# Attention stage: short and long query tiles alternate, the products of a pair stand in the next short tile's four steps, and the last pair is computed plainly

## The chip, the cores and the metric

The kernel runs on one core of a Trainium2 chip, as one launch. The metric is the time of one execution on the device in microseconds; the time of a kernel is the median of its runs. All data is float32. TensorE (PE) multiplies, VectorE (DVE) and ScalarE (ACT) work on vectors, GpSimd (POOL) too, and SyncE (SP) issues most DMAs.

## The reference, cut to what matters

There are two blocks over 2048 tokens of width 1024. The first (attention over a window, two recurrent mixers, output projection) and the projections of the second are not touched. The change is in the last stage, which computes this:

```
s = q . k^T * 64**-0.5, masked to the selected keys (k_sel = 256) of keys 0..t
a = softmax(s) @ v * silu(z_a)                       # 8 heads, 2 key/value heads
g = sigmoid(gates + merge_bias)
y = g[0] * (a @ w_branch_a) + g[1] * (b @ w_branch_b)   # 512 -> 1024, twice
x = x + y @ w_out                                    # 1024 -> 1024
```

The branch inputs b, the gates g, the mask as an additive row ("bias") and the keys and values are there when the stage starts, in SBUF (keys, values) or in device memory (the others).

## The kernel before, in words

**Tiles and steps.** A tile is 128 queries; tile t sees t+1 blocks of 128 keys ("key tiles", so tile 1 has 2 and tile 14 has 15). The 16 tiles are taken in the order of the table `ORDER`, two at a time as a "pair" of places in it. A tile takes 4 steps (`PAIRS_A`), each with one head of either key/value group, so the stage has 64 steps; 8 steps (`BLOCKS_OF`) make a pair. In step s PE computes the scores of step s+1 (L2698, in pieces of up to 512 keys), the values product of step s-1 (L2723), and the transposes of step s's probabilities (L2711). DVE adds the bias and takes the maximum (`mask`, L2851), ACT computes the exponentials (L2824) and copies the transposes out of PSUM (L2830).

**Denominators and join.** When a tile is done, at the first step of the next one (c == 0), DVE turns the sums into reciprocals and spreads them (L2911, L2913), PE transposes those (L2731, product "d"), and DVE joins them with the gate and the values product into aT (`join_heads`, L2864 and L2870).

**Dense products.** The two tiles of a pair form the two halves of a 2x2 block product done with 7 products in place of 8 (`HALVES`: 1, 2, 6, 7, 4, 5, 3). There are 7 for branch b (b1 to b7), 7 for branch a (a1 to a7) and 7 for w_out (p1 to p7), 21 for a pair. Products of kind a and b have 16 matmul records each in the profile (L2757), those of kind p 8 records of 512 columns (L2773); in both cases two records are one matmul of the program. The products of a pair are issued during the 8 steps of the next pair by the tables `DENSE_EARLY` and, for the last two pairs, `DENSE_LATE`; the ones of the last pair come after all attention steps. In a step the first named product stands behind the scores' first two pieces, the others are laid between the groups of transposes (`turn_probabilities`, `share`); a group is two pieces of 512 keys, so a tile of up to 4 key tiles has one group in a step and a tile of 14 has four.

**Banks.** A product's result lies in one PSUM bank from `SPARE`. In all steps before the last pair's that is one and the same bank (bank 7), for the d products as well: PE waits in `spare_for` until DVE has taken the product before it (`take`; one operation per product, two for b5, a5 and p5). `DENSE_LATE` uses three banks.

**The other queues.** POOL gates and adds the branch results (L2632, L2638, L2639), forms the sums T and Sy that are the operands of the products 6, 7, 5, 4 and 3 (`moving_sums`, L2613 to L2616; `stationary_sums`, L2622 to L2625) and adds the result to x (L2647), then stores it. The take of p1 waits until all four gated sums of the pair are there. SP loads, in an order written out by hand, the bias and queries, z_a, the branch inputs and gates ("rest", 2.5 MB a pair), x, and the weights of the products, 1 MB at a time, into a ring of 5 buffers (`fetch_weights`).

## Time and profile before

| | us |
|---|---|
| median of 3 runs | 3582.37 (3580.89 to 3587.21) |
| the profiled execution, its own time | 3585.65 |
| its span, first to last instruction | 3583.8 |
| of it the attention stage | from 2713.97 to the end |
| PE busy over the span | 3455.6 |

How it is read: a row of the page or the timeline starts with the time since the span's start and the duration of the merged records; "x16" is the number of records. What stands in brackets is the idle time of the engine before the row and what ended it. PEclk is the TensorE clock granted in a stretch as a share of 2.4 GHz.

### The profile page before, as it was taken

The page shows a single profiled execution, that of the slowest core. Times are in us where ns is not written, and L with a number is a line of the kernel's source. Part 1 is how long each engine was busy: PE and PEld are TensorE (multiplying, and loading weights), DVE is VectorE, ACT ScalarE, POOL GpSimd, SP SyncE. Part 2 cuts the span into 40 slices and gives each one's busy share as a digit, 9 for nine tenths or more (in the row PEclk, how much of TensorE's full clock was granted, in tenths as well). Part 3 has the DMA queues.
Part 4 walks back from the last instruction along what each step waited for, and adds up shares of the span by engine and source line. Part 5 has one row for each costly group of instructions (what it writes and reads, how often), then busy time and mean ns, then how long its engine had stood idle before and what let it go on. Part 6 is the DMA issues. An engine that isn't in the chain of part 4 may idle for free. (4 is left out here: it accounts for less than half of the span.)

```text
span 3583.8 us, 70722 instructions
## 1 busy us (share of the span) xinstructions
PE 3455.6 (96%) x28380; PEld 2676.9 (75%) x28380; DVE 1960.2 (55%) x4848; ACT 1626.6 (45%) x3703; POOL 736.3 (21%) x978
## 2 busy tenths in 40 slices
PE   6999999996999999999999999999998999999998
PEld 5888988885666666668777888777886677677665
DVE  5223333336777777534688788666685444444332
ACT  2222333324444455312677666777763344444310
POOL 0000000004455444310000000111110322223244
PEclk9999999998999999999999999999999999999998
DMA  9111111114122222241111114333335554444675
GB/s 310 61 48 54 54 54 54 54 70 145 71 77 89 90 83 83 75 149 49 50 55 52 53 62 161 114 127 115 103 104 192 208 179 152 174 172 168 216 263 230
DMA packets 180440, 414.21 MB, mean 116 GB/s; under 512 B 38320, under 2 KB 120256, under 8 KB 158272
## 3 DMA queue, kind: packets, MB, share of 16 engines
q1 hardware_dynamic: 171440, 399.89, 31.9%
q0 software_dynamic: 2304, 8.39, 0.6%
q8 instruction: 190, 3.11, 0.4%
q10 hardware_dynamic: 6416, 2.08, 0.2%
q14 instruction: 90, 0.74, 0.1%
HBM read 299.16 MB, written 111.15 MB: 114 GB/s over the span
## 5 line engine op out<-in xcount | busy, mean ns | idle before, releaser
L2830 ACT ACTIVATE at_pT<-at_bank 128x512 f32<-128x512 f32 (+3 forms) x320 | 154.5, 531 | 486.5 <-PE at_bank L2711 486.2
L2048 PEld LDWEIGHTS p_bank<-p_hT,w_in_rest 128*128 128x128 f32 x3072 | 345.4, 192 | 14.0 <-issue 12.4
L2048 PE MATMUL p_bank<-p_hT,w_in_rest 128*128 128x128 f32 x3072 | 349.9, 276 | 1.3 <-DVE p_st L2332 1.3
L325 PE MATMUL p_bank<-p_hT,w_in_rest 128*128 128x128 f32 x2720 | 349.2, 275 | 0.0
L325 PEld LDWEIGHTS p_bank<-p_hT,w_in_rest 128*128 128x128 f32 x2720 | 326.4, 192 | 0.0
L2169 ACT ACTIVATE p_r<-p_acc,p_mid 128x384 f32<-128x384 f32 (+13 forms) x224 | 293.1, 1308 | 60.4 <-DVE p_acc L2359 56.1
L2039 PE MATMUL p_bank<-arena,p_hT 128*128 128x512 f32 (+2 forms) x768 | 242.5, 468 | 1.3 <-ACT p_hT L2163 1.3
L2229 ACT ACTIVATE p_r<-p_bank,ahead_rows 128x512 f32<-128x512 f32 (+3 forms) x304 | 168.1, 635 | 155.6 <-PE p_bank L2142 143.6
L325 PE MATMUL p_bank<-p_hT,arena 128*128 128x128 f32 x1632 | 228.9, 276 | 3.7 <-ACT p_hT L421 2.9
L2347 DVE SCALAR_TENSOR_TENSOR p_acc<-p_r,ahead_rows,p_acc 128x512 f32<-128x512 f32 (+3 forms) x266 | 172.7, 703 | 102.7 <-ACT p_r L2229 100.3
L2130 PE MATMUL p_bank<-p_hTg,arena 128*128 128x256 f32 x1024 | 226.7, 381 | 1.7 <-ACT arena L2191 1.7
L2130 PE MATMUL p_bank<-p_hTg,w_in_rest 128*128 128x256 f32 x1024 | 228.2, 381 | 0.0
L2851 DVE CUSTOM_DVE_ANT_0 at_s<-at_bank,at_bias 128x512 f32<-128x512 f32 (+3 forms) x312 | 173.3, 608 | 99.1 <-PE at_bank L2698 89.5
L2130 PEld LDWEIGHTS p_bank<-p_hTg,w_in_rest 128*128 128x128 f32 x1024 | 192.7, 190 | 42.0 <-issue 15.9
L2130 PEld LDWEIGHTS p_bank<-p_hTg,arena 128*128 128x128 f32 x1024 | 193.2, 190 | 39.6 <-issue 13.2
L325 PEld LDWEIGHTS p_bank<-p_hT,arena 128*128 128x128 f32 x1632 | 204.7, 192 | 7.4 <-issue 4.1
L2039 PEld LDWEIGHTS p_bank<-arena,p_hT 128*128 128x128 f32 x768 | 142.6, 191 | 89.8 <-issue 69.5
L2365 DVE TENSOR_SCALAR_CACHE_REDUCE p_tie<-p_acc,p_mid 128x384 f32<-128x384 f32 (+13 forms) x126 | 186.3, 1479 | 13.9 <-ACT p_mid L2171 9.8
L2711 PEld LDWEIGHTS at_bank<-ident,at_s 128*128 128x128 f32 x1088 | 122.7, 142 | 44.0 <-issue 36.7
L2711 PE MATMUL at_bank<-ident,at_s 128*128 128x128 f32 x1088 | 149.2, 277 | 3.9 <-ACT at_pT L2830 2.9
L2824 ACT ACTIVATE at_s<-at_s,at_nm 128x384 f32<-128x384 f32 (+15 forms) x128 | 152.5, 1200 | 0.8 <-DVEq L2859 0.8
L277 POOL TENSOR_TENSOR arena<-arena 128x1 f32<-128x1 f32 x16 | 3.1, 191 | 722.9 <-ACT p_xn L413 722.9
(468 smaller groups left out, 6614.4 us busy)
## 6 DMA issues: line engine op xcount, KB each, us to landing
arena<-combined SPq DMA_DIRECT2D x112, 1024.0 KB, 4.9
stage<-p_st SPq DMA_DIRECT2D x15, 1856.0 KB, 5.9
arena<-stage SPq DMA_DIRECT2D x15, 1856.0 KB, 7.7
at_rest<-stage SPq DMA_DIRECT2D x16, 1280.0 KB, 9.0
stage<-x_or_pr SPq DMA_DIRECT2D x128, 128.0 KB, 1.8
combined<-p_hT SPq DMA_DIRECT2D x16, 896.0 KB, 4.2
p_ada<-in_ada_w SPq DMA_DIRECT2D x8, 1024.0 KB, 9.4
p_xt<-in_x SPq DMA_DIRECT2D x16, 512.0 KB, 3.3
```

What stands on the lines that cost most here:

```text
L325: last = mm(out, w_in(k, at, at + P), hT[:, k, 1:P + 1], start=(k == 0), stop=(k == KD - 1))
L2039: last = mm(bank[:, 0:width], hTs[:, n % 2, k, :], weights(k, c, c + width), start=(k == 0), stop=(k == KD - 1))
L2048: last = mm(bank[:, m * P:(m + 1) * P], weights(k, c + m * P, c + (m + 1) * P), hTs[:, n % 2, k, :], start=(k == 0), stop=(k == KD - 1))
L2130: last = mm(gate_bank[:, 0:2 * P], weights(k, c, c + P), hTg[:, g % 2, k, :], start=(k == 0), stop=(k == KD - 1))
L2169: ch.link(f(flat(r[:, :, :])[:, 0:L], acc[:, slot.buf_a, 0:L], ACT.Sign, scale=-1.0, bias=m, accum_out=tally[:, 0:1]))
L2229: f(r[:, q, 0:width_], FRONT[q][:, 0:width_], ACT.Relu, scale=wi[:, slot.a, head:head + 1]).then_inc(S["relu_done"], 1)
L2347: last = stt(part, r[:, q, 0:width_], sgn, part, ALU.mult, ALU.add)
L2365: ch.link(ts(tie[:, 0:L], acc[:, slot.buf_b, 0:L], m[:, 0:1], 0.0, ALU.is_ge, ALU.add, accum_out=cnt[:, 0:1]))
L2711: last = tr(TURNED[j % 2][:, e * P:(e + 1) * P], s[:, step % 2, g, at + e * P:at + (e + 1) * P], ident[:, :])
L2824: f(s[:, step % 2, g, 0:w], s[:, step % 2, g, 0:w], ACT.Exp, scale=-1.0, bias=nm[:, n % 2, h:h + 1], accum_out=den[:, n % 2, h:h + 1]).the ...
L2830: f(flat(pT[:, g, at // P:(at + wide) // P, :]), TURNED[j % 2][:, 0:wide], ACT.Copy).then_inc(S["pT_taken"], 1)
L2851: v.tensor_tensor_reduce(out=s[:, step % 2, g, at:at + w], in0=FRONT[front_of(j) + g][:, 0:w], in1=bias_of(n)[:, at:at + w], scale=HEAD ** ...
```

## The change

`ORDER` now alternates short and long tiles (4, 15, 1, 14, 3, 12, 2, 11, 5, 10, 6, 9, 7, 8, 13, 0). The b products of a pair move into its own second tile's steps (`DENSE`, places 4 to 6), and its 7 a and 7 p products into the four steps of the next pair's first tile (places 0 to 3); place 7 has none. The bank stays bank 7 for all of these, and three banks rotate from step 60 on. The product p7 is taken by two dependent DVE operations, p4 by a copy. The last pair (tiles 13 and 0) has plain products: four for b, four for a (`plain_branch`, 32 records each) and four for w_out (`plain_project`, 16 records each), most of them in tile 0's steps and four after them; their weights come straight from the inputs, w_out's into parts of s and pT that are free by then. Its vector work is on DVE and its stores are on SP. The denominators of a tile are now computed in that tile's last step (`denominators`). The cut diff:

```diff
-ORDER = (2, 4, 6, 8, 10, 12, 14, 15, 13, 11, 9, 7, 5, 3, 1, 0)
+ORDER = (4, 15, 1, 14, 3, 12, 2, 11, 5, 10, 6, 9, 7, 8, 13, 0)
...
-LATE_PAIR = PAIRS - 1
-DENSE_EARLY = (("b1", "b2", "b6"), ("b7", "b4", "b5"), ("b3", "a1", "a2"), ("a6", "a7", "a4"), ("a5", "a3", "p1"), ("p2", "p6"), ("p7", "p4"), ("p5", "p3"))
-DENSE_LATE = (("b1", "b6", "b7"), ("b2", "b5", "b4"), ("b3", "a1", "a6"), ("a7", "a2", "a5"), ("a4", "a3", "p1"), ("p2", "p6"), ("p7", "p5"), ("p4", "p3"))
-LATE_BANK = {"d": 0, "1": 0, "2": 0, "6": 1, "7": 2, "5": 1, "4": 2, "3": 1}
+LAST = PAIRS - 1
+FIRST_DENSE = ((), (), (), ("b1", "b2"), ("b6", "b7"), ("b4", "b5"), ("b3",), ())
+DENSE = (("a1", "a2", "a6", "a7"), ("a4", "a5", "a3", "p1"), ("p2", "p4"), ("p6", "p7", "p5", "p3"), ("b1", "b2"), ("b6", "b7"), ("b4", "b5", "b3"), ())
+LAST_DENSE = (("a1", "a2", "a6"), ("a7", "a4", "a5", "a3"), ("p1", "p2", "p4"), ("p6", "p7", "p5", "p3"), ("B00", "B01"), ("A00", "A01"), ("B10", "B11"), ("P00", "P01"))
+END_DENSE = ("A10", "A11", "P10", "P11")
+LATE_STEP = STEPS - PAIRS_A
...
+    if m > LAST:
+        return tuple((name, LAST) for name in END_DENSE)
+    names = (FIRST_DENSE if m == 0 else LAST_DENSE if m == LAST else DENSE)[step % BLOCKS_OF]
+    return tuple((name, m - 1 if name[0] in "ap" else m) for name in names)
...
-                bank = LATE_BANK[name[-1]] if late else 0
+                bank = rotated % 3
+                rotated += step >= LATE_STEP
...
+                def fetch_end_wo():
+                    sp.wait_ge(S["turned"], 2 * blocks_before(LATE_STEP))
+                    sp.wait_ge(S["pv_done"], LATE_STEP)
+                    for h in range(2):
+                        rows = lambda k, w: A["w_out_2"][0][k * P:(k + w) * P, 512 * h:512 * h + 512].rearrange("(k p) n -> p k n", p=P)
+                        for k in (0, 3):
+                            load(f"wo_loaded{h}", s[:, h, k // 3, P:P + 3 * 512].rearrange("p (k n) -> p k n", k=3), rows(k, 3))
+                        load(f"wo_loaded{h}", flat(pT[:, h, 1:9, :]).rearrange("p (k n) -> p k n", k=2), rows(6, 2))
...
+                    if at == (3 if m < LAST else 2) and 1 <= m <= LAST:
+                        fetch_rest(m)
+                    if at == (6 if m < LAST else 5) and 1 <= m <= LAST:
+                        fetch_x(m)
+                    if step == LATE_STEP + 1:
+                        fetch_end_wo()
...
-                            pe.wait_ge(S["aT_ready"], 2 * m + 2)
+                            pe.wait_ge(S["aT_ready"], 2 * m + (2 if q == 3 else 1))
...
+                def plain_branch(name, m):
+                    e, h = int(name[1]), int(name[2])
+                    bank, w = spare_for(name, m), weights_of(name, m)
+                    if name[0] == "B":
+                        pe.wait_ge(S["rest_loaded"], 32 * (m + 1))
+                        src = rest[:, e, 0:512].rearrange("p (k t) -> p k t", t=P)
+                    else:
+                        pe.wait_ge(S["aT_ready"], 2 * m + e + 1)
+                        src = aT[:, e, :, :]
+                    for b in range(4):
+                        for k in range(4):
+                            at = 1024 * (k % 2) + 512 * h + b * P
+                            last = mm(bank[:, b * P:(b + 1) * P], w[k // 2][:, at:at + P], src[:, k, :], start=(k == 0), stop=(k == 3))
+                        if b == 3:
+                            last.then_inc(S["spare_done"], 1)
+                        yield
+
+                def plain_project(name, m):
+                    e, h = int(name[1]), int(name[2])
+                    bank = spare_for(name, m)
+                    pe.wait_ge(S[f"wo_loaded{h}"], 48)
+                    for k in range(8):
+                        pe.wait_ge(S["y_added"], USES.y_place[f"A{e}{k // 4}", m])
+                        last = mm(bank[:, :], y[:, e, k // 4, k % 4 * P:k % 4 * P + P], end_wo(h, k), start=(k == 0), stop=(k == 7))
+                        if k == 7:
+                            last.then_inc(S["spare_done"], 1)
+                        if k % 2:
+                            yield
+
+                def dense(names):
+                    for name, m in names:
+                        yield from {"p": project, "P": plain_project, "A": plain_branch, "B": plain_branch}.get(name[0], branch)(name, m)
+
...
+                    elif q == 7 and kind == "p":
+                        tt(u3, bank, c12, ALU.add).then_inc(S["u3"], 1)
+                        dve.wait_ge(S["u3"], m + 1)
+                        last = tt(c21, u3, c21, ALU.subtract)
...
+                    elif q == 4 and kind == "p":
+                        last = v.tensor_copy(c21, bank)
...
+                def take_plain(name, m):
+                    kind, e, h = name[0], int(name[1]), int(name[2])
+                    bank = SPARE[USES.bank[name, m]][:, :]
+                    dve.wait_ge(S["spare_done"], place[name, m] + 1)
+                    if kind == "B":
+                        dve.wait_ge(S["o_added"], 4 * m)
+                        tt(yb[:, e, h, :], bank, gate("b", e, h), ALU.mult).then_inc(S["spare_taken"], 1)
+                    elif kind == "A":
+                        tt(y[:, e, h, :], bank, gate("a", e, h), ALU.mult).then_inc(S["spare_taken"], 1)
+                        dve.wait_ge(S["spare_taken"], place[name, m] + 1)
+                        tt(y[:, e, h, :], y[:, e, h, :], yb[:, e, h, :], ALU.add).then_inc(S["y_added"], 1)
+                    else:
+                        c = slice(512 * h, 512 * h + 512)
+                        dve.wait_ge(S["x_loaded"], 32 * (m + 1))
+                        tt(o[:, e, c], bank, o[:, e, c], ALU.add).then_inc(S["spare_taken"], 1)
+
...
+                def denominators(n):
+                    dve.wait_ge(S["probs"], 2 * PAIRS_A * (n + 1))
+                    v.reciprocal(rnum[:, :], den[:, n % 2, :]).then_inc(S["rden_small"], 1)
+                    dve.wait_ge(S["rden_small"], n + 1)
+                    v.tensor_copy(rden[:, :, :], spread(rnum[:, :].unsqueeze(2), [P, 8, HEAD])).then_inc(S["rden_ready"], 1)
+
+                for step in range(-1, STEPS + 1):
                     n, c = step // PAIRS_A, step % PAIRS_A
-                    names, m = dense_of(step), step // BLOCKS_OF - 1
-                    turning = c == 0 and 1 <= n <= TILES
-                    if turning:
-                        dve.wait_ge(S["probs"], 2 * step)
-                        v.reciprocal(rnum[:, :], den[:, (n - 1) % 2, :]).then_inc(S["rden_small"], 1)
-                        dve.wait_ge(S["rden_small"], n)
-                        v.tensor_copy(rden[:, :, :], spread(rnum[:, :].unsqueeze(2), [P, 8, HEAD])).then_inc(S["rden_ready"], 1)
+                    names = dense_of(step) if step >= 0 else ()
                     if step + 1 < STEPS:
                         mask(step + 1, 0)
-                    if turning:
+                    if c == 0 and n >= 1:
                         join_heads(n - 1)
-                    for name in names[:1]:
-                        take(name, m)
+                    take_all(names[:1])
                     if step + 1 < STEPS:
                         mask(step + 1, 1)
-                    for name in names[1:]:
-                        take(name, m)
+                    if c == PAIRS_A - 1 and step >= 0:
+                        denominators(n)
+                    take_all(names[1:])
         S.close()
```

Three places in the order of the instructions follow; a row gives the line, the operation, output and operands, and the number of matmuls of the program (two records of the profile each; one for a transpose by ident).

Before, PE, the steps of tile 3 (4 key tiles, place 13 in `ORDER`) with the products a5, a3, p1, p2, p6 on the one bank:

```order
L2757 MATMUL at_bank<-at_T,arena 128x128 x8
L2711 MATMUL at_bank<-ident,at_s 128x128 x8
L2757 MATMUL at_bank<-at_aT,arena 128x128 x8
L2773 MATMUL at_bank<-arena,at_y 128x512 x4
L2698 MATMUL at_bank<-KT,at_qT 128x512 x2
L2773 MATMUL at_bank<-arena,at_y 128x512 x4
L2723 MATMUL at_bank<-at_pT,VC 64x128 x8
L2711 MATMUL at_bank<-ident,at_s 128x128 x8
L2773 MATMUL at_bank<-arena,at_Sy 128x512 x4
```

Now, PE, the first two steps of tile 1 (2 key tiles, place 2), from the d product on, with a1, a2, a6, a7, then a4, a5, a3, p1, on the same one bank:

```order
L2770 MATMUL at_bank<-ident,at_rden 128x128 x4
L2762 MATMUL at_bank<-at_pT,VC 64x128 x32
L2799 MATMUL at_bank<-at_aT,arena 128x128 x8
L2750 MATMUL at_bank<-ident,at_s 128x128 x4
L2799 MATMUL at_bank<-at_aT,arena 128x128 x8
L2799 MATMUL at_bank<-at_T,arena 128x128 x16
L2737 MATMUL at_bank<-KT,at_qT 128x256 x2
L2799 MATMUL at_bank<-at_T,arena 128x128 x8
L2762 MATMUL at_bank<-at_pT,VC 64x128 x4
L2750 MATMUL at_bank<-ident,at_s 128x128 x4
L2799 MATMUL at_bank<-at_T,arena 128x128 x8
L2799 MATMUL at_bank<-at_aT,arena 128x128 x8
```

A step of a short tile held two or three products and holds four now, of which up to three follow each other with no attention work between them ("x16" is a6 and a7).

Now, PE, the same tile's last step, with p6, then p7, p5, p3 in one row, up to the next d product:

```order
L2737 MATMUL at_bank<-KT,at_qT 128x512 x4
L2815 MATMUL at_bank<-arena,at_Sy 128x512 x4
L2762 MATMUL at_bank<-at_pT,VC 64x128 x4
L2737 MATMUL at_bank<-KT,at_qT 128x512 x2
L2737 MATMUL at_bank<-KT,at_qT 128x384 x2
L2750 MATMUL at_bank<-ident,at_s 128x128 x4
L2815 MATMUL at_bank<-arena,at_Sy 128x512 x12
L2737 MATMUL at_bank<-KT,at_qT 128x512 x4
L2770 MATMUL at_bank<-ident,at_rden 128x128 x4
```

Three products of kind p now stand in one piece ("x12"). The third place is the end of PE's program. Before, behind the last attention step:

```order
L2731 MATMUL at_bank<-ident,at_rden 128x128 x4
L2723 MATMUL at_bank<-at_pT,VC 64x128 x2
L2757 MATMUL at_bank<-at_rest,arena 128x128 x8
L2757 MATMUL at_bank<-at_T,arena 128x128 x16
L2757 MATMUL at_bank<-at_rest,arena 128x128 x8
...
L2773 MATMUL at_bank<-arena,at_y 128x512 x8
L2773 MATMUL at_bank<-arena,at_Sy 128x512 x12
```

Now, from the same d product to the last row:

```order
L2770 MATMUL at_bank<-ident,at_rden 128x128 x4
L2762 MATMUL at_bank<-at_pT,VC 64x128 x2
L2832 MATMUL at_bank<-at_aT,arena 128x128 x32
L2843 MATMUL at_bank<-at_s,at_y 128x512 x6
L2843 MATMUL at_bank<-at_pT,at_y 128x512 x2
L2843 MATMUL at_bank<-at_s,at_y 128x512 x6
L2843 MATMUL at_bank<-at_pT,at_y 128x512 x2
```

Behind the last d product stood 21 products and stand four plain ones, which are twice as long each.

## Rows read from the trace of the kernel before

**Rows 1.** The page: span, and the costliest group of ACT in this stage
```profile
span 3583.8 us, 70722 instructions
...
L2830 ACT ACTIVATE at_pT<-at_bank 128x512 f32<-128x512 f32 (+3 forms) x320 | 154.5, 531 | 486.5 <-PE at_bank L2711 486.2
```
**Rows 2.** Stretches of the stage: length, busy PE, PEld, DVE, ACT, POOL, then PEclk, DMA
```profile
2714.00:2729.00 15.00, 14.02 (x92) 8.54 (x92) 6.87 (x27) 10.22 (x26) 2.37 (x4) 0.77 0.87 330
...
2797.00:3181.00 384.00, 378.83 (x3061) 271.65 (x3060) 170.89 (x473) 167.71 (x271) 97.30 (x91) 1.00 0.50 175
3181.00:3396.00 215.00, 209.11 (x1621) 148.94 (x1622) 89.32 (x232) 78.55 (x146) 64.74 (x61) 1.00 0.57 200
...
3512.70:3583.80 71.10, 56.38 (x288) 39.92 (x288) 17.69 (x26) 0.00 (x0) 31.31 (x29) 0.87 0.53 199
sum 869.80, PE 828.06 PEld 587.11 DVE 354.84 ACT 306.87 POOL 258.85; mean PE 103.51 PEld 73.39 DVE 44.35 ACT 38.36 POOL 32.36
```
**Rows 3.** Timeline of PE: d products, which begin a tile's first step
```profile
2729.04 0.66 PE L2731 MATMUL at_bank<-ident,at_rden 128*128 128x128 f32 x4
2750.42 0.66 PE L2731 MATMUL at_bank<-ident,at_rden 128*128 128x128 f32 x4
...
3475.49 0.63 PE L2731 MATMUL at_bank<-ident,at_rden 128*128 128x128 f32 x4 [1.64 <-DVE at_rden L2913]
3512.69 0.63 PE L2731 MATMUL at_bank<-ident,at_rden 128*128 128x128 f32 x4 [1.46 <-DVE at_rden L2913]
```
**Rows 4.** Waits of PE in the stage: total, times, longest
```profile
PE at_bank L2731 <- DVE at_rden L2913: 12.1, 14, 1.6
```
**Rows 5.** Timeline of PE in a step of tile 15
```profile
3084.23 3.71 PE L2723 MATMUL at_bank<-at_pT,VC 128*64 128x128 f32 x64
3087.87 1.99 PE L2698 MATMUL at_bank<-KT,at_qT 64*128 64x512 f32 x8
3089.79 1.09 PE L2711 MATMUL at_bank<-ident,at_s 128*128 128x128 f32 x8
3090.72 1.02 PE L2773 MATMUL at_bank<-arena,at_y 128*128 128x512 f32 x2
```
**Rows 6.** Timeline of PE: products one behind the other on three banks
```profile
3500.03 3.60 PE L2773 MATMUL at_bank<-arena,at_Sy 128*128 128x512 f32 x8
3503.47 3.60 PE L2773 MATMUL at_bank<-arena,at_y 128*128 128x512 f32 x8
...
3519.57 1.95 PE L2757 MATMUL at_bank<-at_rest,arena 128*128 128x128 f32 x16
3521.35 3.74 PE L2757 MATMUL at_bank<-at_T,arena 128*128 128x128 f32 x32
```
**Rows 7.** Timeline of PE: products one behind the other on one bank
```profile
3397.91 2.05 PE L2757 MATMUL at_bank<-at_T,arena 128*128 128x128 f32 x16
...
3401.40 2.05 PE L2757 MATMUL at_bank<-at_aT,arena 128*128 128x128 f32 x16 [0.56 <-DVE at_y L2900]
3404.24 3.70 PE L2773 MATMUL at_bank<-arena,at_y 128*128 128x512 f32 x8 [0.78 <-DVE at_y L2902]
```
**Rows 8.** Timeline of DVE: the take of p5, two operations
```profile
3503.67 0.69 DVE L2899 TENSOR_TENSOR at_yb<-at_bank,at_yb 128x512 f32<-128x512 f32 x1 [3.48 <-PE at_bank L2773]
...
3504.28 0.68 DVE L2900 TENSOR_TENSOR at_yb<-at_bank,at_yb 128x512 f32<-128x512 f32 x1
```
**Rows 9.** Timeline of PE behind two idle times, and the granted clock
```profile
3462.63 3.65 PE L2757 MATMUL at_bank<-at_T,arena 128*128 128x128 f32 x16 [2.24 <-POOL at_T L2616]
...
3476.92 3.36 PE L2757 MATMUL at_bank<-at_T,arena 128*128 128x128 f32 x16
...
3462.00:3466.00 4.00, 3.37 (x16) 3.40 (x16) 0.00 (x0) 0.00 (x0) 0.48 (x1) 0.58 0.63 246
```
**Rows 10.** Timeline: the last store's issue
```profile
3578.47 0.57 POOL L2651 DMA_DIRECT2D out<-at_o  x1 [0.30 <-POOL at_o L2647]
```

More of the change, by code:

```diff
@@ L2483, in __init__ @@
         self.place, self.bank, self.free = {}, {}, {}
-        self.last_of_slot, self.y_place = {}, {}
-        last = {}
-        for step in range(STEPS + BLOCKS_OF):
-            late = step >= BLOCKS_OF * LATE_PAIR
-            n, m = step // PAIRS_A, step // BLOCKS_OF - 1
-            names = ([("d", n - 1)] if step % PAIRS_A == 0 and 1 <= n <= TILES else []) + [(name, m) for name in dense_of(step)]
+        self.loads, self.loads_of, self.last_of_load, self.loaded = [], {}, [], []
+        self.y_place = {}
+        last, in_buffer, rotated = {}, [0] * RING_W, 0
+        for step in range(STEPS + 1):
+            n = step // PAIRS_A
+            names = ([("d", n - 1)] if step % PAIRS_A == 0 and n >= 1 else []) + list(dense_of(step))
             for name, of in names:
@@ L2577, in _ @@
                 fetched = RING_W
-                for step in range(STEPS + BLOCKS_OF):
+                for step in range(STEPS + 1):
                     n, c = step // PAIRS_A, step % PAIRS_A
+                    m, at = step // BLOCKS_OF, step % BLOCKS_OF
                     if c == 0 and 1 <= n and n + 1 < TILES:
@@ L2776, in project @@
                         yield
-                def dense(step, names):
-                    for name in names:
-                        yield from (project if name[0] == "p" else branch)(name, step // BLOCKS_OF - 1)
-                for step in range(-1, STEPS + BLOCKS_OF):
+                def plain_branch(name, m):
[14 more added lines that the diff above has]
+                        yield
@@ new lines, in take_all @@
+                def take_all(names):
+                    for name, m in names:
+                        (take_plain if name[0] in "ABP" else take)(name, m)
+                def denominators(n):
[3 more added lines that the diff above has]
+                    v.tensor_copy(rden[:, :, :], spread(rnum[:, :].unsqueeze(2), [P, 8, HEAD])).then_inc(S["rden_ready"], 1)
```

115 lines of the change are left out of this document (65 added, 50 removed).

## The prediction, on record before the changed kernel ran

> **What bounds the kernel now.** I read the page first, then a table of busy time by stretches, then the timeline of PE. The stage lasts 869.8 us of the 3583.8 us span [rows 1, 2], and PE's busy share says that it is the bound: 378.83 of 384 us in the middle [rows 2]. Its busy time flatters it, though, since it counts drains and half-clock time. So I set the stage against the time that its matmuls need back to back, and look at what is left.
>
> The prices per piece, start to start. Values: 3.64 us for 16 key tiles (3084.23 to 3087.87), 0.228 each. Scores: 1.92 us for 8 key tiles; I take 1.70 without the switch that follows (two key/value groups on 64 rows each go side by side, so 8 records of 512 columns need half of the 3.44 us of [rows 6]), 0.212 each. Transposes: 0.93 us for 8, of which I take 0.89 [rows 5]. A product of kind a or b needs 1.78 us (3519.57 to 3521.35) and one of kind p 3.44 us [rows 6]. One key tile in one step is then 0.212 + 2 x 0.112 + 0.228 = 0.664 us, and there are 136 key tiles in 4 steps, 544 of them: 361 us. Eight pairs of 14 x 1.785 + 7 x 3.44 = 49.1 us are 393 us, and the sixteen d products 7 us. Work is 761 us, and **109 us of the stage are lost**.
>
> Where they are lost: from 2797 to 3181 (tiles 8 to 13 in `ORDER`, 78 key tiles, 63 products) the work is 207.2 + 147.3 + 2.7 = 357.2 us of 384, so 26.8 us go in 24 steps. From 3181 to 3396 (36 key tiles, 42 products) it is 195.6 of 215, 19.4 us in 16 steps [rows 2]. That is 1.1 to 1.2 us a step, of which the wait for the denominators makes 0.6 to 1.6 us per tile, 12.1 us in all [rows 4]. Without it a step loses about 0.95 us in switches and short bank waits. The start loses some 15 us (two tiles in 36 us to 2750.42, work 21 us) [rows 3], and the end loses 21.5: 71.1 us for 49.6 us of work, at a clock of 0.87 [rows 2].
>
> **The change part by part.**
>
> Plain last pair. Eight products of 32 records and four of 16 records of 512 columns are 8 x 3.57 + 4 x 6.88 = 56.1 us, where the Strassen form has 49.1 [rows 6]. Work rises by 7 us to 768 us.
>
> The end. Behind the last d product (0.56 us) stand values (0.3), the wait for the join (two DVE operations, about 1.3 us), 2 x 3.57 and 2 x 6.88 us, a take of 0.8 and a store of 5.3 us (the last issue at 3578.47 against the end of the span [rows 10]). Sum 29.2 us in place of 71.1. Its work is 21.4 us, so 7.8 are lost, and 8.5 us with what A11's sum may hold up, in place of 21.5.
>
> The start. Tile 4 took 21.4 us for four steps, 4.7 us a step without its DMA wait [rows 3], with ACT and DVE as the bound. It comes first now, and its first steps run at the low clock (0.77 in that stretch [rows 2]). I get 3 + 4 x 4.7 us, b1 and b2 (3.6) and the scores of tile 15 (5.1), so its first d product is due near 2744, against 20.8 us of work: loss 9 us in place of 15. The load of the bias grows to 1 MB ahead of rest and weights, which I cost at nothing, since b1 is not due before step 3, some 18 us in; without that cover it is 2 to 3 us.
>
> Denominators. They are made a step earlier now, and the 12.1 us of [rows 4] go. DVE waits there for the exponentials of the running step, which ACT makes before that step's transposes, so nobody behind it is held up. The losses per step below are those without this wait.
>
> The long tiles. They keep three steps with two, two and three b products, laid between transposes: 0.95 us each. The fourth step has no product. ACT copies there at 0.53 us each on average, 8 copies in a step of the longest [rows 1], behind its two exponentials, while PE has 3.6 us of transposes to give: I take 1.5 us for it. At the first step of a long tile behind a short one the values product that used to cover the join is 0.6 us long, DVE has four masks ahead of the join, and b1 waits for the bank: up to 1.1 us for the shortest, none for tile 7, 2.5 us in all. Seven tiles at 4.4 us and this make **33 us**.
>
> The short tiles, on which the forecast rests. All 14 products stand on one bank, and between most of them there is nothing else for PE. What that costs is in the timeline: from the end of a3's row (3401.40 + 2.05) p1 starts 0.79 us later, "0.78 <-DVE at_y"; a3 starts 3.49 us after a5, though 8 transposes lie between, since the take of a5 has two operations [rows 7]. The second adds 0.61 us [rows 8], and where it depends on the first, as p7's does now, I estimate 0.7. So start to start it is 2.05 + 0.8 = 2.85 us for a, 3.49 for a5, 4.43 for p, 5.15 for p7, 5.04 for p5. Walked through tile 1 in PE's order from d to d: step one 0.56 + 3.64 + 4 x 2.85 = 15.6; step two 3.1 (a4 with values and transposes behind it) + 3.49 + 2.85 + 4.43 = 13.9; step three 4.7 + 5.55 (scores of the long tile behind p4) = 10.25; step four 6.65 + 5.15 + 5.04 + 5.4 = 22.25. That is 62.0 us for 50.4 us of work (36.6 us products, the rest attention): 11.6 us lost. In tiles 3, 2, 5, 6 and 7 the attention pieces also cover the waits behind a1, a7 and p1; four single and two double waits stay, about 8 us, and 2 us of switches: 10.1 each. Six tiles: **62 us**. Tile 13 has transposes between nearly all products; only the doubled takes show, 6.5 us. Tile 0 has three banks: 3 us. POOL is not late in this: it needs four gated sums (2.6 us each) and the four of Sy by p6, some 15 us after the last take of kind a, by my walk.
>
> The queues. The ring's loads are tied to the products: a load waits for the product five loads earlier, over 20 us ahead in the walk, and the memory moved up to 330 GB/s in the opening stretch [rows 2]. Seven p weights in some 30 us are 230 GB/s. I cost them at nothing. w_out for the end is issued in step 61, with two steps (about 16 us) to P00 for its 4 MB; at 330 GB/s the first half lands in time. If it doesn't, 2 to 4 us.
>
> Sum of losses: 9 + 62 + 33 + 6.5 + 3 + 8.5 = 122 us, with work 768 us: 890 us for the stage in place of 869.8, and with the 1 us that the parts' rounding leaves, 21 us more. On the profiled execution's own 3585.65 us that is 3606.7. Its time lies 3.3 us over the median, so the median to come is 3582.4 + 21 = **3603 us**.
>
> **The rivals.**
>
> The clock falls in the short tiles (slower still). Behind an idle time of 2.24 us a product took 3.65 us where 1.95 is usual, at 0.58 granted, that is at 1.2 GHz in part of it; behind 1.64 us and a d product it took 3.36 us. Behind 1.46 us nothing fell [rows 3, 9]. The idle time behind p7 will be 1.5 to 1.6 us and is followed by one of 1.4. A fall in each of seven tiles costs 7 x 1.7 = 12 us: 3615. For it speaks that the idle times come in series, against it that PE is busy for 3.5 us between them. The Trainium skill (TensorE: Matmul & The Clock Gate, section "A second HAM failure mode: psum-queue depth-cycling") tells of just this: small idle times between groups that cycle through banks make the clock swing; by that rule the 12 us are due. The trace has single falls only.
>
> All losses are waits for the bank, and switches cost nothing (faster). Then the loss belongs to products, 23 us for 63 in the middle, 0.37 each [rows 2], and a long tile with its seven loses 2.6 us in place of 4.4, a short one 8 to 8.5 in place of 10.1. Less 2 x 6 for the short and 15 for the long tiles: 3576. It decides for faster once long tiles lose under 0.5 us a step together with short ones under 9 us. Against it: the scores' 8 records end 0.2 us late with no bank in play [rows 5]. The same skill page (section "HAM oscillation") found no further gain from a second PSUM buffer in one kernel; if one bank were free here too, the single waits would go altogether and the sum would fall by over 40 us, but [rows 7] show the wait.
>
> Little changes. The waits are as I say but the start and the end give 15 us more than I count, because attention chains of short steps, which cost PE time before, are covered everywhere now: 3583 to 3588.
>
> A transfer is late. Rest (2.5 MB), the long tile's bias and the ring meet in the fourth step of the short tiles; 2 us there in seven places: 3617.
>
> **How the numbers follow.** The forecast as summed has a chance of 0.60; its own range is 3592 to 3613 (the short tiles at 9 to 11.5 us, the long ones at 4 to 5). The clock 0.14, a late transfer 0.06, little change 0.09, faster 0.11. A measurement of this kernel tells 0.2%, 7 us, from no change. For 8 in 10 the range goes from 3587, into the case of little change, to 3619, over the clock's case. Faster by over 0.2% has 0.12, within it 0.07, slower 0.81.
>
> **What would show it.** Idle time of PE before the matmuls of lines 2799 and 2815 put down to DVE's takes, near 50 us in all where [rows 7] now has 0.6 and 0.8 us in single places; d products no longer waiting for the denominators; d to d some 62 us for tile 1; the last d product about 29 us before the end; PEclk at 1.0 in the short tiles if the clock's rival is wrong. The forecast is wrong if the short tiles lose under 7 us each, or if the idle times stand at loads.

## The result, and the profile after

| | before | after |
|---|---|---|
| median, us (runs on one chip in one session) | 3581.63 (3579.85 to 3587.21, 4 runs) | 3623.11 (3621.63 to 3623.80, 4 runs) |
| ratio of after to before | | 1.0106, 95% interval 1.0094 to 1.0118 |
| span of the profiled execution, us | 3583.8 | 3621.5 |
| of it the attention stage | 869.8 | 907.1 |
| work by the prediction's prices | 761 | 768 |
| lost | 109.1 | 139.0 |

The change makes the kernel slower: the medians are 41.5 us apart (1.16%), and the ratio with its interval says 1.06% (0.94 to 1.18); the forecast was slower by 21 us. The stage starts at 2714.40 and takes 907.1 us where 890 were forecast, 37.3 more than before. The stages ahead of it, which no kernel here touches, differ by up to 8 us between profiled executions, so kernels are compared below by the length of this stage. One execution of the kernel with three banks took 4486.56 us at a granted clock of 0.75 and is in neither the median nor the ratio given for it. "Lost" is the time from one d product to the next less what its matmuls need by the prediction's prices, which are kept for every kernel.

The clock and the stretches first: the table of busy time of after, for tiles 4, 15, 1 and 14 and for the end behind the last d product.

```profile
core 0: us, PE busy (x) PEld busy (x) DVE busy (x) ACT busy (x) POOL busy (x), PEclk, DMA share, GB/s
2714.00:2745.40 31.40, 28.61 (x189) 19.09 (x189) 15.42 (x58) 16.03 (x36) 3.95 (x5) 0.84 0.87 342
2745.40:2797.66 52.26, 49.81 (x475) 39.02 (x473) 21.72 (x65) 31.09 (x47) 4.07 (x4) 1.00 0.26 94
2797.66:2859.32 61.66, 54.33 (x311) 32.47 (x309) 21.39 (x51) 10.46 (x29) 26.47 (x25) 1.00 0.63 230
2859.32:2913.28 53.96, 51.09 (x474) 40.58 (x473) 22.94 (x67) 28.10 (x45) 5.92 (x6) 1.00 0.38 139
...
3594.20:3621.50 27.30, 22.05 (x105) 13.67 (x103) 6.13 (x9) 0.00 (x0) 0.00 (x0) 1.00 0.08 29
```

Tile 1 takes 61.7 us, and its transfers run at 230 GB/s; the granted clock is 1.00 in every stretch from tile 15 on, and at the end too, where [rows 2] has 0.87. Next, what PE waited for in the stage (us in total, times, longest). Lines 2799 and 2815 are the products of kind b or a and of kind p, where [rows 7] has the old lines 2757 and 2773.

```profile
PE at_bank L2815 <- DVE at_yb L2968: 9.9, 7, 1.5
PE at_bank L2799 <- DVE at_y L2977: 9.0, 7, 1.4
PE at_bank L2815 <- DVE at_yb L2977: 8.8, 7, 1.4
PE at_bank L2750 <- ACT at_pT L2901: 8.2, 24, 0.7
PE at_bank L2799 <- DVE at_y L2962: 4.9, 6, 0.8
PE at_bank L2799 <- DVE at_zR L2935: 4.8, 6, 1.3
PE at_bank L2815 <- DVE at_y L2979: 4.7, 6, 0.8
```

The wait for the denominators [rows 4] is gone. The three first rows are products behind the doubled takes of p7, a5 and p5, seven times each, once per crowded tile. With two more kinds (a6 to a7, and b5 to b3 in the long tiles) the waits on DVE's takes come to some 46 us. No row names a load.

The timeline of PE in tile 1, steps one and four:

```profile
2801.89 2.05 PE L2799 MATMUL at_bank<-at_aT,arena 128*128 128x128 f32 x16
2803.77 0.60 PE L2750 MATMUL at_bank<-ident,at_s 128*128 128x128 f32 x4
2804.77 2.05 PE L2799 MATMUL at_bank<-at_aT,arena 128*128 128x128 f32 x16 [0.40 <-DVE at_y L2960]
2807.61 2.05 PE L2799 MATMUL at_bank<-at_T,arena 128*128 128x128 f32 x16 [0.78 <-DVE at_y L2962]
2810.44 2.05 PE L2799 MATMUL at_bank<-at_T,arena 128*128 128x128 f32 x16 [0.79 <-DVE at_y L2964]
...
2843.57 3.60 PE L2815 MATMUL at_bank<-arena,at_Sy 128*128 128x512 f32 x8
2848.68 3.70 PE L2815 MATMUL at_bank<-arena,at_Sy 128*128 128x512 f32 x8 [1.51 <-DVE at_yb L2968]
2853.77 3.70 PE L2815 MATMUL at_bank<-arena,at_Sy 128*128 128x512 f32 x8 [1.38 <-DVE at_yb L2977]
2857.40 1.99 PE L2737 MATMUL at_bank<-KT,at_qT 64*128 64x512 f32 x8
```

The a products start 2.84 us apart with nothing between them, against 1.78 back to back [rows 6], p7 to p5 takes 5.11, p5 to p3 5.09. The same engine in the last step of tile 14, which has no product:

```profile
2902.61 1.13 PE L2737 MATMUL at_bank<-KT,at_qT 64*128 64x512 f32 x4
2903.67 3.50 PE L2762 MATMUL at_bank<-at_pT,VC 128*64 128x128 f32 x60
2907.10 1.09 PE L2750 MATMUL at_bank<-ident,at_s 128*128 128x128 f32 x8
2908.50 1.04 PE L2750 MATMUL at_bank<-ident,at_s 128*128 128x128 f32 x7 [0.31 <-ACT at_pT L2901]
2909.94 1.06 PE L2750 MATMUL at_bank<-ident,at_s 128*128 128x128 f32 x8 [0.40 <-ACT at_pT L2901]
2911.25 1.04 PE L2750 MATMUL at_bank<-ident,at_s 128*128 128x128 f32 x7 [0.25 <-ACT at_pT L2901]
2912.22 1.13 PE L2737 MATMUL at_bank<-KT,at_qT 64*128 64x512 f32 x4
```

The groups of transposes start 1.31 to 1.44 us apart though eight need 0.89 [rows 5]: the engine waits for ACT's copies (`L2901`). ACT in turn waits for each group:

```profile
2909.20 0.98 ACT L2901 ACTIVATE at_pT<-at_bank 128x512 f32<-128x512 f32 x2 [0.26 <-PE at_bank L2750]
```

ACT is busy for 1.0 to 1.1 us of each group and idle for 0.26 to 0.43, PE idle for 0.25 to 0.40, so the pace is that of copies and transposes handing two banks to each other. The step takes 9.6 us for 7.6 us of work.

### The profile page after: what moved, and what is told of

Same layout as the page of the kernel before. It is cut to its first block and busy times, and to the rows that moved or that the text cites. A ratio compares the mean times of both kernels' runs of the same rounds, so it can differ in the third digit from the quotient of the medians.

```text
span 3621.5 us, 70737 instructions
## 1 busy us (share of the span) xinstructions
PE 3468.2 (96%) x28420; PEld 2680.1 (74%) x28420; DVE 1952.3 (54%) x4847; ACT 1625.2 (45%) x3703; POOL 702.4 (19%) x948
## 5 line engine op out<-in xcount | busy, mean ns | idle before, releaser
L2901 ACT ACTIVATE at_pT<-at_bank 128x512 f32<-128x512 f32 (+3 forms) x320 | 154.5, 531 | 563.2 <-PE at_bank L2750 562.8
L2130 PEld LDWEIGHTS p_bank<-p_hTg,w_in_rest 128*128 128x128 f32 x1024 | 192.7, 190 | 42.0 <-issue 15.9
L2130 PEld LDWEIGHTS p_bank<-p_hTg,arena 128*128 128x128 f32 x1024 | 193.2, 190 | 39.5 <-issue 13.2
L2365 DVE TENSOR_SCALAR_CACHE_REDUCE p_tie<-p_acc,p_mid 128x384 f32<-128x384 f32 (+13 forms) x126 | 186.3, 1479 | 13.1 <-ACT p_mid L2171 9.0
L2895 ACT ACTIVATE at_s<-at_s,at_nm 128x640 f32<-128x640 f32 (+15 forms) x128 | 152.4, 1199 | 3.1 <-DVE at_nm L2927 2.9
```

The costliest lines, as they stand in the source:

```text
L2130: last = mm(gate_bank[:, 0:2 * P], weights(k, c, c + P), hTg[:, g % 2, k, :], start=(k == 0), stop=(k == KD - 1))
L2365: ch.link(ts(tie[:, 0:L], acc[:, slot.buf_b, 0:L], m[:, 0:1], 0.0, ALU.is_ge, ALU.add, accum_out=cnt[:, 0:1]))
```

## The experiments

The theory: products crowded on one bank, with no attention work between them, each wait for DVE's take. The rivals after the result: one of the other edits costs it (the order of tiles, the plain end), or the long tiles do. All kernels are the changed one with the edit shown, unless "before" is named.

| kernel | median us | ratio to before, 95% interval | stage us | lost us |
|---|---|---|---|---|
| three banks in crowded tiles | 3613.55 | 1.0083, 1.0063 to 1.0103 | 896.9 | 128.8 |
| b3 in step eight, ahead | 3621.84 | 1.0102, 1.0085 to 1.0119 | 905.4 | 137.6 |
| b3 in step eight, between transposes | 3611.68 | 1.0071, 1.0055 to 1.0088 | 891.9 | 123.9 |
| products spread | 3578.78 | 0.9985, 0.9975 to 0.9994 | 861.3 | 93.5 |
| before, new order alone | 3619.85 | 1.0094, 1.0077 to 1.0111 | 904.2 | 143.3 |
| before, denominators early alone | 3573.09 | 0.9964, 0.9950 to 0.9979 | 851.9 | 91.2 |
| order undone | 3606.55 | 1.0056, 1.0040 to 1.0073 | 888.6 | 120.7 |
| spread, order undone | 3581.18 | 0.9986, 0.9976 to 0.9996 | 860.5 | 92.7 |
| spread, old order with tile 13 last but one | 3581.47 | 0.998, 0.9971 to 0.999 | 859.5 | 91.8 |
| spread, join ahead of the masks | 3581.09 | 0.9982, 0.9973 to 0.9991 | 860.3 | 92.5 |

A ratio goes by runs of before on the same chip, whose medians lay between 3581.6 and 3587.3; so the ratio decides between kernels whose medians are near.

**Three banks.** In the four crowded steps the products rotate over three banks, for which the scores give up their second pair:

```diff
+def rotates(step):
+    return step >= LATE_STEP or (step >= BLOCKS_OF and step % BLOCKS_OF < PAIRS_A)
...
-                bank = rotated % 3
-                rotated += step >= LATE_STEP
+                bank = rotated % 3 if rotates(step) else 0
+                rotated += rotates(step)
...
+                pair = 0 if rotates(at_step - 1) or at_step >= LATE_STEP else j % 2
```

> The changed kernel, but in the four steps of each short tile the products rotate over three PSUM banks instead of one; to free them, the scores issued in these steps use one pair of banks instead of two. Theory (the short tiles lose their time in PE waiting for the single bank): PE's waits for the takes of the a and p products, 43 us in the changed kernel's profile (L2977, L2968, L2979, L2964, L2962, L2960), nearly vanish. The scores with one pair of banks cost up to 1.3 us per extra block of 512 keys, some 2 to 3 us per short tile. Expected 3623 - 40 + 17 = about 3600 us, short tiles at 4 to 7 us lost instead of 11. Rival (the waits only stand where the time would go anyway, to POOL's sums, the takes or the loads): waits change their name, the time stays within 7 us of 3623.

The stage got 10.2 us shorter, where some 23 were expected; the rival, a time within 7 us of 3623, is missed too, but narrowly. Its two largest waits:

```profile
PE at_bank L2758 <- DVE at_mx L2943: 21.8, 24, 1.2
PE at_bank L2771 <- ACT at_pT L2922: 8.2, 24, 0.7
```

and two rows of its timeline, step four of tile 1:

```profile
2838.43 1.52 PE L2758 MATMUL at_bank<-KT,at_qT 64*128 64x384 f32 x4 [0.80 <-DVE at_mx L2943]
...
2840.37 10.46 PE L2836 MATMUL at_bank<-arena,at_Sy 128*128 128x512 f32 x24
```

p7, p5 and p3 run without a gap, 10.46 us where after has 13.8 from the start of p7 to the end of p3 (2843.57 to 2857.40): the bank was what they waited for. In exchange the scores (line 2758) wait for DVE's masks, 21.8 us in 24 places, more than the 17 us that were expected, and the long tiles, for which the expectation has no term, pay too. The six short tiles went from 68.3 to 46.6 us lost, the long ones from 45.6 to 52.8 and tile 13 from 7.3 to 11.5.

**b3 into the empty step, ahead of the transposes.** The table alone; a lone product of a step stands "first", ahead of the values:

```diff
-DENSE = (..., ("b4", "b5", "b3"), ())
+DENSE = (..., ("b4", "b5"), ("b3",))
```

> The changed kernel, but b3 stands in the long tile's fourth step, which had no product, instead of the third. Theory (an attention step without a product is held up by ACT's copies of the transposes): PE's wait for these copies (L2750 by L2901), 8.2 us in 24 places, falls to under 3 us, and the wait behind b5 (L2799 by L2977, 4.0 us) goes too, since b3 no longer follows b5; together 8 to 9 us faster: about 3615 us. Rival (the long tiles lose by switching between kinds of matmul, and by the join): b3 only moves its switches, no more than 3 us.

b3 no longer waits behind b5's two takes (4.0 to 1.0 us), but the transposes still stand alone and wait for ACT, 8.4 us in 25 places. The stage gained 1.7 us where 8 to 9 were expected. That is the size the rival gave, but its reason, that b3 only moves its switches, does not survive the next run.

**The same b3, laid between the transposes.** A lone product now goes between the groups:

```diff
-                    first, others = dense(names[:1]), dense(names[1:])
-                    left = 4 * len(names[1:])
+                    ahead = int(len(names) != 1)
+                    first, others = dense(names[:ahead]), dense(names[ahead:])
+                    left = 4 * len(names[ahead:])
```

> As the kernel with b3 in step four, but a lone product is laid between the groups of transposes and not ahead of the values product; b3 ahead of them had left PE's wait for ACT's copies at 8.4 us. Theory (a step is held up by the copies when nothing stands between its transposes, wherever else its product is): PE's wait for the copies falls below 3 us and the time to about 3616 us, 5 to 6 less. Rival (four more switches between transposes and pieces of a product cost as much as the waits, 0.1 us each): 3620 to 3623 us.

The stage is 15.2 us shorter than after's and the median 11.4 us lower, where 5 to 6 were expected. The edit also lays tile 15's b3, alone in its third step, between the transposes; the fourth step of that tile stays bare. The last step of tile 14:

```profile
2899.69 1.13 PE L2737 MATMUL at_bank<-KT,at_qT 64*128 64x512 f32 x4
2900.75 3.50 PE L2762 MATMUL at_bank<-at_pT,VC 128*64 128x128 f32 x60
2904.18 1.09 PE L2750 MATMUL at_bank<-ident,at_s 128*128 128x128 f32 x8
2905.11 0.61 PE L2799 MATMUL at_bank<-at_rest,arena 128*128 128x128 f32 x4
2905.58 1.03 PE L2750 MATMUL at_bank<-ident,at_s 128*128 128x128 f32 x7
2906.45 0.61 PE L2799 MATMUL at_bank<-at_rest,arena 128*128 128x128 f32 x4
2907.02 1.06 PE L2750 MATMUL at_bank<-ident,at_s 128*128 128x128 f32 x8
...
2909.74 1.13 PE L2737 MATMUL at_bank<-KT,at_qT 64*128 64x512 f32 x4
```

The groups start 1.40 and 1.44 us apart, just as without the product, and a quarter of b3 fits into each gap. The step grew from 9.61 to 10.05 us and holds 1.78 us more work: the product is nearly free there. The seven long tiles lose 31.9 us where after lost 45.6; the short ones did not change. The 13.7 us add up: 4.0 of waits behind b5 that are gone, 8.0 in the six fourth steps that take the product in, 1.3 each, and 1.7 in tile 15.

**The products spread.** Fourteen products in eight steps in place of four, with the order, the bank and the end of after:

```diff
-DENSE = (("a1", "a2", "a6", "a7"), ("a4", "a5", "a3", "p1"), ("p2", "p4"), ("p6", "p7", "p5", "p3"), ("b1", "b2"), ("b6", "b7"), ("b4", "b5", "b3"), ())
+DENSE = (("a1", "a2", "a6"), ("a7", "a4", "a5"), ("a3", "p1"), ("p2", "p4"), ("p6", "p7"), ("p5", "p3"), ("b1", "b2", "b6"), ("b7", "b4", "b5", "b3"))
...
-                    if at == (6 if m < LAST else 5) and 1 <= m <= LAST:
+                    if at == (7 if m < LAST else 5) and 1 <= m <= LAST:
```

> The changed kernel with its order of tiles and its plain last pair, but the 21 products of a pair spread over the eight steps as 3, 3, 2, 2, 2, 2, 3 and 4 (a and p first, then b). Theory (crowding on one bank): single waits behind a2, a4 and p1 and both waits in the fourth step go from the short tiles; these lose about 7 us instead of 11.3, the long ones about 5 instead of 6.5; 7 x 6 = 40 us faster, about 3583 us. Rival (the alternating order itself costs, since short steps cover little): most of the time stays, over 3610 us.

This is the main proof. The stage is 45.8 us shorter than after's, and the median, 3578.78 where about 3583 was expected, lies 44 under it and 0.15% under before; the rival (over 3610) is refuted. The six short tiles lose 28.8 us for 68.3, the seven long ones 39.6 for 45.6. Of the 39.5 us that the short tiles regain, some 33 are waits of PE that left (41 us in them before, under 8 now). What PE waits for:

```profile
PE at_bank L2815 <- DVE at_zR L2935: 4.1, 5, 1.3
PE at_bank L2750 <- ACT at_pT L2901: 3.7, 9, 0.7
PE at_bank L2799 <- DVE at_yb L2977: 3.7, 6, 0.8
```

and p2 in tile 1, which scores, values and scores now enclose:

```profile
2826.80 1.99 PE L2737 MATMUL at_bank<-KT,at_qT 64*128 64x512 f32 x8
2828.72 3.70 PE L2815 MATMUL at_bank<-arena,at_y 128*128 128x512 f32 x8
2832.35 0.66 PE L2762 MATMUL at_bank<-at_pT,VC 128*64 128x128 f32 x8
2832.94 1.77 PE L2737 MATMUL at_bank<-KT,at_qT 64*128 64x512 f32 x8
```

p2 did not wait, since the take of p1 had 1.9 us of scores over it, and p4 behind it had 2.8 us of cover. Between most products there is now such a piece, and the single bank is nearly enough; the singles of 0.8 us that stay make 2.5 and 2.7 us in all.

**Before, with the new order of tiles alone.**

```diff
-ORDER = (2, 4, 6, 8, 10, 12, 14, 15, 13, 11, 9, 7, 5, 3, 1, 0)
+ORDER = (4, 15, 1, 14, 3, 12, 2, 11, 5, 10, 6, 9, 7, 8, 13, 0)
...
-                    if ORDER[2 * m] == TILES - 2:
+                    if max(ORDER[2 * m:2 * m + 2]) >= TILES - 2:
```

> The kernel before with nothing changed but the order of tiles (4, 15, 1, 14, 3, 12, 2, 11, 5, 10, 6, 9, 7, 8, 13, 0), its tables of products, its last pair and its denominators as they were. Theory: each short tile now carries 12 products of kind a and b in four steps of three, two of them in one piece, so two short waits a step of 0.8 us show where the two transposes groups of a long tile covered them: 5 us per pair, some 30 us in all, less 3 us at the start; about 3605 to 3610 us. Rival (the order alone costs nothing, only the table that puts all 14 products in the short steps does): within 7 us of 3582.

The order costs the old structure 34.4 us in the stage, and the median, 3619.85, lies 10 us over the expected 3605 to 3610; the rival (no loss) is refuted. The largest waits:

```profile
PE at_bank L2731 <- DVE at_rden L2913: 13.3, 13, 2.7
PE at_bank L2698 <- DVE at_mx L2851: 8.6, 9, 2.0
PE at_bank L2757 <- DVE at_zR L2864: 6.9, 7, 1.7
```

Of the scores' 8.6 us, 8.1 are in the scores of tile 13, which begin in the last steps of tile 8 and for which the last pair's three banks leave one pair: tiles 8 and 13 lose 11.0 and 15.9 us, where in before the tiles in the same two places of `ORDER`, 3 and 1, lost 5.6 and 8.5. Some 1.5 us of tile 13's loss are not a wait: behind the idle time of 2.0 us its first values product ran slow, at 0.66 granted from 3440 to 3445. Short tiles lose 4.4 to 9.4 us here.

**The order undone in the changed kernel**, its table kept (the first diff line of the last, the other way round).

> The changed kernel with the order of tiles of before (2, 4, 6, ... 3, 1, 0), all else as changed: its table with all 14 products in a pair's first four steps, early denominators, plain last pair. If the table is what costs, the single bank's waits now stand beside tiles of 5 to 15 key tiles, where transposes cover some: about 3610 us. If the alternating order is what costs, the time falls under the kernel before: under 3575 us.

The median, 3606.55, is near the 3610 of the first case and far from the second's 3575. The stage is 18.5 us shorter than after's, 18.8 longer than before's. The order and the crowded table share the loss. The first tile of each pair is crowded here too, but in tiles 10, 14, 13 and 9 the crowd has transposes around it: they lose 6.9, 6.4, 6.8 and 7.4 us, while tiles 6, 5 and 1, with at most two pieces of 512 keys, lose 12.1, 11.2 and 12.9. One wait on a load appears, 4.0 us at the very start: tile 2 is over sooner than tile 4, and b1's weights, or the load ahead of them in the queue, are not there at 2730.

**Spread, and the order undone.**

> The spread table (3, 3, 2, 2, 2, 2, 3, 4 products in the eight steps) with the order of tiles of before, early denominators and the plain last pair. Theory (the waits come from crowding, the order matters only where steps are short): the 109 us lost before, less 12 of the denominators, less 13 at the end, plus 7 us of plain work, so 3584 - 18 = about 3566 us, which would be the fastest. Rival (the alternating order helps once the table is spread, since every pair then has the same work): slower than the spread kernel's 3579 us.

The expected 3566 us did not come: the median is 3581.18, 15 over it, and 2.4 over that of the spread kernel with the new order, which is within the noise. With the products spread the order is worth nothing, 860.5 against 861.3 us. A wait of 3.9 us on the weights of b1 stands at the start here too; the other 11 us of the miss were not separated. The last pair's table still asks fourteen products of one tile; that is now tile 1, which loses 12.8.

**Spread, old order, with tile 13 last but one.**

```diff
+ORDER = (2, 4, 6, 8, 10, 12, 14, 15, 11, 9, 7, 5, 3, 1, 13, 0)
```

> The changed kernel with the spread table (three, three, two, two, two, two, three and four products) and tiles ordered 2, 4, 6, 8, 10, 12, 14, 15, 11, 9, 7, 5, 3, 1, 13, 0: almost the order of before, but tile 13 stands last but one, so that the fourteen products which the last pair asks of one tile lie in a long tile, and tile 1 carries seven. With the order of before and the same table tile 1 lost 12.8 us and tile 13 lost 3.5. My theory (a crowded product waits for its bank unless attention pieces lie between): tile 1 loses about 5, tile 13 about 7.3 as in the changed kernel, and the stage gets 4 us shorter, 856 us; 3577 us median. Rival (it is the last pair's own products or its late loads that cost, not the crowding): tile 13 loses 11 to 13, and the stage stays at 860.

Tiles 1 and 13 lose 8.9 and 8.8 us, 17.7 together, where the kernel before this lost 12.8 and 3.5. The expectation counts seven products in tile 1, but as the second tile of its pair it carries eleven (p6, p7, p5, p3 and b1 to b7), four of them in its last step, and 4.5 of its 8.9 us are waits on takes. So the crowd there got thinner and did not go. The stage is 1.0 us shorter, within what two profiled executions differ; this test settles neither side.

**Spread, with the join ahead of the masks on DVE.**

```diff
+                    if c == 0 and n >= 1:
+                        join_heads(n - 1)
                     if step + 1 < STEPS:
                         mask(step + 1, 0)
-                    if c == 0 and n >= 1:
-                        join_heads(n - 1)
```

> The changed order with the spread table, and on DVE the two operations that join a finished tile's heads stand ahead of the first masks of the next step, where they stood behind them. One reading of the wait at lines 2968 and 2935 (b1 behind the join, 4.1 us in five places with the spread table): b1's bank comes free earlier, these waits go, 3 to 4 us faster than the spread table alone, 3575 us. Rival: the masks are what scores and exponentials wait for; put behind a join that itself waits for the values, they make the scores wait for their banks at sixteen tile ends by up to 1 us, and the time stays or grows by up to 8 us.

The wait for the join left the list (4.1 us before), but a new row stands there:

```profile
PE at_bank L2799 <- DVE at_y L2960: 3.4, 4, 1.2
```

The take of the first product now stands behind join and masks alike, and the product after it waits, 3.4 us. The wait changed its place in DVE's order and not its size, so the gain of 3 to 4 us did not come: the stage is 1.0 us shorter than with the spread table alone. The rival's waits of the scores did not come either.

**Before, with the denominators early alone.** Taken at the tile's last step, as the change does:

```diff
-                    if turning:
-                        dve.wait_ge(S["probs"], 2 * step)
-                        v.reciprocal(rnum[:, :], den[:, (n - 1) % 2, :]).then_inc(S["rden_small"], 1)
...
+                    if c == PAIRS_A - 1 and 0 <= step < STEPS:
+                        dve.wait_ge(S["probs"], 2 * (step + 1))
+                        v.reciprocal(rnum[:, :], den[:, n % 2, :]).then_inc(S["rden_small"], 1)
```

> The kernel before with one part of the change alone: the denominators of a tile are computed in its last step. Theory (the wait is taken away and nothing takes its place): PE's 12.1 us of waiting for them (L2731) go, 12 us faster, about 3572 us where the kernel before has 3584. Rival (the d product is next held up by the take of the product before it, on the same bank): 4 us or less of it remain as gain.

The two largest waits of PE that are left:

```profile
PE at_bank L2757 <- POOL at_T L2616: 5.6, 2, 3.4
PE at_bank L2773 <- DVE at_yb L2889: 4.2, 2, 3.2
```

The row of [rows 4] is gone and nothing took its place; the median fell by 12.0 us against the runs of before beside it (3585.14). The stage of the profiled execution is shorter by 17.9, which is 6 more than the wait that went. Some 3 of these 6 are the clock: the two slow products of [rows 9], 3.65 and 3.36 us in before, took 2.02 and 2.05 us here at a granted clock of 1.00, so before's stage of 869.8 us holds them as a cost of the clock. The first of them stood behind almost the same idle time:

```profile
3458.78 2.02 PE L2757 MATMUL at_bank<-at_T,arena 128*128 128x128 f32 x16 [2.23 <-POOL at_T L2616]
```

The rest was not separated. This is the fastest kernel of the study, and the one part of the change that was shown to pay by itself. The plain last pair was never run alone; with it the end loses 5.7 us where before lost 21.5, and the pair's products need 7 us more, so it pays too if nothing else hangs on it, which was not shown.

## Why the prediction was right in direction and short in size

The forecast was 3603, the time is 3623.1, outside the range up to 3619. By its own sum, against the profiled execution, 3606.7 stands against 3623.3, 16.6 us short; the losses are 139.0 us where 122 were forecast.

The kind of loss was right and its size was not. Neither sign of error that the prediction named appeared: the short tiles lost more than 7 us each, and no idle time stands at a load.

**Right.** The denominators' wait left (worth 12 us by itself). The prices of the waits hold: 2.84 us from a to a (2.85 forecast), 5.11 and 5.09 behind p7 and p5 (5.15 and 5.04), 3.34 behind a5 (3.49), 61.7 us for tile 1 (62.0), some 46 us of waits on takes (near 50), no wait on a load. The start lost 10.2 (9), tile 13 7.3 (6.5), tile 0 1.9 (3). That the crowd on one bank does it is shown by spreading it, which gave back 45.8 us of the stage, and by the three banks, behind which p7, p5 and p3 run without a gap.

**The step that failed** is the term of the long tiles, "Seven tiles at 4.4 us and this make 33 us": they lose 45.6. Three parts of the excess of 12.6 us can be named. The bare step was put at 1.5 us; it loses 2.0 in tile 14, 1.5 to 2.3 in the seven tiles and 13.1 in all, 2.6 us more than forecast. b3, third in its step and behind b5's two takes, waits 4.0 us in six tiles, a wait that the step's price of 0.95 us, taken from the old table, did not have. The first b product behind the join waits 4.8 us in all where 2.5 were counted. The rest, 3.7 us, was not separated; switches for products cut into pieces between the transposes may be in it, which no run shows. What the term missed above all is a gain that was lost: a product laid between transposes costs 0.44 us of time there, since the hand-over with ACT leaves PE the gaps, and 1.8 where it stands elsewhere. Moving b3 there took 13.7 us off the long tiles, so that with it the term comes to 31.9, near the forecast, for another table than the one that was forecast.

**Short tiles.** 68.3 us against 62. Tile 1 lost 12.1 (11.6), though it took 0.3 us less than the walk's 62.0: the walk put its work at 50.4 us, the prices give 49.6. Tiles 3, 2, 5, 6 and 7 lost 11.1 to 11.4 (10.1). Their waits were overstated and the switches understated: tile 7 waits 1.5 + 1.4 + 1.4 + 3 x 0.8 = 6.7 us (8 forecast), so 4.4 of its 11.1 are no waits (2 us of switches forecast). That these 4.4 us are switches between kinds of matmul is argued and not shown; a product split over two groups of transposes has four such changes.

**The end.** 5.7 us lost, 8.5 forecast; 27.3 us from the last d product, 29.2 forecast. Behind the join's wait of 1.39 us the plain products run without a gap (the d product, then A10 and A11, then P10):

```profile
3594.17 0.60 PE L2770 MATMUL at_bank<-ident,at_rden 128*128 128x128 f32 x4
...
3596.53 7.38 PE L2832 MATMUL at_bank<-at_aT,arena 128*128 128x128 f32 x64 [1.39 <-DVE at_aT L2941]
3603.75 5.32 PE L2843 MATMUL at_bank<-at_s,at_y 128*128 128x512 f32 x12
```

**The reference.** 3.3 us were taken off because the profiled execution of before lay over the median. After has no such offset (3623.27 and 3623.11). The stages ahead vary from one execution to the next, so this correction had no ground in what changed; with 3606.7 the forecast would still have been 16 short. The 1 us "that the parts' rounding leaves" has no row behind it either: 761 and 109 us make the stage's 869.8 to 0.2 us. And the terms of its own walk for the start add to 30.5 us, a loss of 9.7 and not 9; 10.2 were measured.

**The rivals.** The clock: idle times of 1.51 and 1.38 us follow each other with 3.7 us of work between them in the six short tiles (0.86 and 0.51 in tile 13), at a granted clock of 1.00, the level of 2.4 GHz; it did not fall. By the section on depth-cycling (the Trainium skill, TensorE: Matmul & The Clock Gate) it should swing there; the trace does not show it, in a kernel whose products stand on one bank where the page's cycle through several. All losses waits, none switches: refuted as far as the prices hold, since 4.4 us of tile 7's loss are no wait, and the long tiles lost 6.5 us each where this rival had 2.6. One bank more: the section "HAM oscillation" of the same page found no gain from a second PSUM buffer in its kernel; here the products' waits did go with three banks, and 10 us were gained in the stage, most of the rest being paid by the scores. A late transfer: none on PE's list. Little change: start and end together gave 1.6 us more than counted, not 15.

## What to carry to other kernels

A product on a single bank costs nothing extra while other work for TensorE that lasts as long as the take stands behind it. The take is 0.7 us here, 1.3 where it has two operations, and with the way there and back PE stood idle for 0.8 and 1.4 to 1.5 us where nothing was behind it. So count products per step against the attention pieces between them before moving them together, and look first for steps whose pace another engine sets (here ACT with its copies), since a product is nearly free there (0.44 us for 1.78). Measure the parts of a compound change alone: here one, the earlier denominators, was worth 12 us, and was buried under 46 us of new waits. A table that lightens one kind of step leaves another bare, and both ends have a price.

## What the runs showed of the hardware that was not expected

TensorE's granted clock stayed at 1.00 through idle times of 1.38 to 1.51 us, two in a row, in six places. In before it read 0.58 in a stretch that holds an idle time of 2.24 us [rows 9]. The length of the idle time alone does not foretell such a fall: with the denominators early the same product behind 2.23 us ran at 1.00, and with the new order alone the clock read 0.66 behind 2.0 us and 1.00 around 2.7 us. The profiled executions of kernels that are equal up to this stage start it between 2713.5 and 2721.6 us.

Seven or eight transposes with two copies behind them keep a pace of 1.31 to 1.44 us alone and 1.40 to 1.44 us with four matmul records of a product in between.
